# Projection tiles of the delta rule's gate computed between the parts of attention

### What does this kernel compute?

```python
h = rms_norm(x, norm_mix_g[l])                       # (1024, 1024)
proj = jnp.einsum('bsd,de->bse', h, w_in[l])
a_q, a_k, a_v, d_qkv, d_z, d_beta, d_alpha = jnp.split(proj, splits, axis=-1)
a_out = chunked_band_attention(a_q, a_k, a_v, ...)   # 8 heads of 64; own chunk of 64 + 8 before it
a_out = rms_norm(a_out, attn_out_norm_g[l])
d_q, d_k, d_v = jnp.split(jax.nn.silu(causal_depthwise_conv(d_qkv, conv_w[l])), 3, axis=-1)
o = gated_delta_rule(d_q, d_k, d_v, d_beta, d_alpha, ...)   # 4 heads of 128, chunks of 64, one state
o = rms_norm(o, dn_out_norm_g[l]) * jax.nn.silu(d_z)        # z is the gate
x = x + jnp.concatenate([a_out, o], axis=-1) @ w_out[l]
h = rms_norm(x, norm_ffn_g[l])
x = x + (jax.nn.silu(h @ w_gate[l]) * (h @ w_up[l])) @ w_down[l]
```

### What was edited?

The four gate tiles leave the projection phase. Their 192 matmuls run six at a time inside the 32 units of attention (`z_fill`), between a unit's transposes and the values of the unit before; their sums use bank 7, and a half tile is copied out after every 24. The silu of all four tiles is one instruction after attention. HT must now live through attention, so attention's own tiles (BIAS, SX, PT) move onto the tiles of the delta rule's q, k and v: q and v are stored to DRAM beside k, and come back through two-deep rings (QR, VR) with the other rings. The solve's tiles move, and it may begin before the last key tile's norm. The last tile projected before attention is now the last value tile, and its transpose falls into attention. The result of the values product moves from bank 7 into bank 6, beside the transposes of the fifth key tile, with two more waits.

```diff
 FREE0 = 1
 USED0 = 2
+
+
+
+FILL = 6
+Z_BANK = 7
+Z_HALVES = 8
+HALF_MM = 24
+Z_SPLITS = {10: 2, 18: 3}
 
 NPF = NF // 2
 GATE, UP = 0, 1
...
@@ -215,8 +219,11 @@
             [("pad_pre", [P, K0 + 1, T], F32), ("GR", [P, 2, NHD, P], F32), ("BR", [P, 2, NHD, P], F32),
              ("DD", [P, 2, NHD, P], F32), ("pad_mid", [P, 2, T], F32), ("NLP", [P, NHD, P], F32), ("EX", [P, NHD, P], F32),
              ("INP", [P, NHD, P], F32), ("KNP", [P, NHD, P], F32)],
-            [("pad_inv", [P, Z0, T], F32), ("LB", [P, BLOCK, BLOCK], F32), ("pad_vt", [P, T], F32),
-             ("TMP", [P, BLOCK, BLOCK], F32), ("YB", [P, BLOCK, BLOCK], F32)],
+            [("pad_inv", [P, DV0 + 2, T], F32), ("TMP", [P, BLOCK, BLOCK], F32), ("YB", [P, BLOCK, BLOCK], F32),
+             ("LB", [P, BLOCK, BLOCK], F32)],
+            [("pad_att", [P, DQ0, T], F32), ("BIAS", [P, 6, KEYS], F32), ("SX", [P, 2 * UNITS, KEYS], F32),
+             ("PT", [P, 2, 2 * KEYS], F32)],
+            [("pad_ring", [P, DV0 + 2, T], F32), ("QR", [P, 2, NHD, P], F32), ("VR", [P, 2, NHD, P], F32)],
             [("pad_uv", [P, 3 * KT, T], F32), ("UV1", [P, 2, HALF], F32)],
             [("pad_wx", [P, 3 * KT + 1, T], F32), ("WX", [P, RING - 4, 2, HALF], F32R)],
             [("pad_hb", [P, KT, T], F32), ("HB1", [P, 8, HALF], F32)],
...
@@ -402,7 +411,7 @@
             first = 8 * s * P
             return slice(first, first + unit_of(v)[2] * P)
 
-        PV_COLS = slice(28 * P, 29 * P)
+        PV_COLS = slice(26 * P, 27 * P)
 
         def main(v):
             return min(unit_of(v)[2], 4)
@@ -427,7 +436,8 @@
             return tile[:, i:i + 1]
 
         def bias_of(pair):
-            return BIAS0[:, :, :] if pair == 0 else BIAS[:, 2 * pair - 2:2 * pair, :]
+            home = 2 * (pair % 3)
+            return BIAS[:, home:home + 2, :]
 
         def turned(v, first, n):
             return PT[:, v % 2, first * P:(first + n) * P]
...
+                sp.wait_ge(S["qd"], m + 1)
+                sp.dma_start(pre[m, QD_AT].rearrange("p (h c) -> p h c", c=P), PROJ[:, DQ0:DQ0 + NHD, tokens(m)]
+                             ).then_inc(S["keys_out"], 16)
+
+            def values_store(sp, m):
+
+                sp.wait_ge(J["free"], SQ0 + FREE0)
+                sp.dma_start(pre[m, V_AT].rearrange("p (h c) -> p h c", c=P), PROJ[:, DV0:DV0 + NHD, tokens(m)]
+                             ).then_inc(S["values_out"], 16)
 
             def solved_store(sp):
 
@@ -556,6 +575,9 @@
                 sp.wait_ge(S["solve"], 2 * BLOCK)
                 for m in range(NT):
                     blocks_store(sp, YB, solved, m)
+                sp.wait_ge(S["solve"], 2 * BLOCK + 1)
+                for m in range(NT):
+                    blocks_store(sp, TMP, solved_t, m)
 
...
+            def bias_load(sp, pair):
+                sp.dma_start(bias_of(pair), bias_rows[pair].rearrange("s p c -> p s c")).then_inc(bias_in if pair < NPAIR - 1 else bias_last_in, 16)
 
             def ring_load(sp, m):
 
@@ -578,7 +603,9 @@
                 load(KN, pre[m, KN_AT], ring_in)
                 ge(sp, S["new_mm"], m - 1)
                 load(UT, solved[m], ring_in)
+                load(VR, pre[m, V_AT], ring_in)
                 ge(sp, S["out_mm"], m - 1)
+                load(QR, pre[m, QD_AT], state_in)
                 ge(sp, S["kv_mm"], m - 1)
                 load(IN, pre[m, IN_AT], state_in)
...
+                    if 0 <= j - 9 - FIRST_PRE < NT // 2:
+                        for m in range(2 * (j - 9 - FIRST_PRE), 2 * (j - 8 - FIRST_PRE)):
+                            values_store(sp, m)
...
+                    if j == U_OUT - 3:
+                        sp.wait_ge(ext_out, 32)
+                        sp.wait_ge(S["keys_out"], 48 * NT)
+                        sp.wait_ge(S["values_out"], 16 * NT)
+                        for pair in range(3):
+                            bias_load(sp, pair)
 
                 solved_store(sp)
-                sp.wait_ge(ext_out, 32)
-                sp.wait_ge(split_done, U_OUT)
-                sp.dma_start(bias_of(0), bias_rows[0].rearrange("s p c -> p s c")).then_inc(bias_in[0], 16)
-                sp.wait_ge(unit_used, U_OUT)
-                for pair in range(1, NPAIR):
-                    sp.dma_start(bias_of(pair), bias_rows[pair].rearrange("s p c -> p s c")).then_inc(bias_in[pair], 16)
+                sp.wait_ge(A["biased"], 2 * NT)
+                bias_load(sp, 3)
+                for j in range(U_OUT, U_OUT + 2):
+                    sp.wait_ge(split_done, j - 1)
+                    unit_dma(sp, j, j % 2)
                 sp.wait_ge(S["pre_out"], 32 * NT)
-                sp.wait_ge(S["keys_out"], 32 * NT)
                 sp.wait_ge(S["block_out"], 16 * 4 * NT + 32 * NT * NHD)
+                sp.wait_ge(A["z"], Z_HALVES // 2 + 1)
                 for m in range(2):
                     ring_load(sp, m)
-                sp.wait_ge(A["biased"], 2 * NT)
-                for j in range(U_OUT, U_OUT + 2):
-                    unit_dma(sp, j, j % 2)
                 for j in range(U_OUT + 2, U_OUT + 4):
                     sp.wait_ge(split_done, j - 1)
                     unit_dma(sp, j, j % 2)
...
+                for j in range(2, U_OUT - 2):
                     unit_split(pool, j % 2, j // 2 + 1, j - 1, j + 1)
                     if 0 <= j - 2 - FIRST_PRE < NT:
                         pre_pool(pool, j - 2 - FIRST_PRE)
@@ -849,6 +881,9 @@
                     pool.wait_ge(A["inv"], v + 1)
                     for s in range(2):
                         pool.tensor_scalar(sx(v, s), sx(v, s), stat(row_inv, v, s), None, ALU.mult).then_inc(A["scaled"], 1)
+                    if v in Z_SPLITS:
+                        j = U_TILE + Z0 + Z_SPLITS[v]
+                        unit_split(pool, j % 2, j // 2 + 1, j - 1, j + 1)
                 for k in range(KT):
                     j = U_OUT + k
                     if k == 0:
@@ -969,6 +1004,15 @@
                 eng.wait_ge(A["turned"], turned_count(v, part))
                 ge(eng, A["pv"], v - 1)
 
+            def z_out(act, half):
+
+                z, th = half // 2, half % 2
+                if th == 0:
+                    act.wait_ge(A["z"], z + 1)
+                else:
+                    act.wait_ge(unit_used, U_TILE + Z0 + z + 1)
+                act.activation(PROJ[:, Z0 + z, th * HALF:(th + 1) * HALF], ps[:, Z_BANK, :], ACT.Copy).then_inc(A["z_out"], 1)
+
             def dn_act_new(act, m):
                 act.wait_ge(S["new_mm"], m + 1)
                 ge(act, S["kv_mm"], m)
...
                                    ACT.Copy).then_inc(banks_free, 1)
                     if t == SV0:
                         side_scale(act, SV0 - 1, SV0 - 5, DHA)
-                for t in range(Z0, NPROJ - 1):
-                    act.wait_ge(unit_used, U_TILE + t + 1)
-                    if t == Z0:
-                        act.wait_ge(S["solve"], 2 * BLOCK)
-                    if t == Z0 + 2:
-                        act.wait_ge(S["block_out"], 16 * 4 * NT + 32 * NT * NHD)
-                    act.activation(proj_banks(t), bank_pair(slot_of(t), 4), ACT.Silu).then_inc(banks_free, 1)
-                    if t < Z0 + 2:
-                        act.wait_ge(G["zero"], 32 * NT)
-                        act.wait_ge(S["solve"], 2 * BLOCK + 1)
-                        for m in range(4 * (t - Z0), 4 * (t - Z0) + 4):
-                            blocks_store(act, TMP, solved_t, m)
-
                 for v in range(NV + 2):
                     if v < NV:
                         for s in range(2):
                             att_exp(act, v, s)
-                    if v == 1:
-                        act.wait_ge(unit_used, U_OUT)
-                        act.activation(proj_banks(NPROJ - 1), bank_pair(slot_of(NPROJ - 1), 4), ACT.Copy).then_inc(banks_free, 1)
                     if v % NT == 4 and v > NT:
                         att_square(act, v // NT - 1)
                     if v >= 2:
@@ -1175,9 +1203,11 @@
                         if tail(w):
                             att_copy(act, w, 2)
                             act.activation(turned(w, 8, 2), ps_cols[:, 24 * P:26 * P], ACT.Copy).then_inc(A["pt1"], 1)
-
-                act.wait_ge(banks_free, U_OUT + BANKS0)
-                act.activation(proj_tile(NPROJ - 1), proj_tile(NPROJ - 1), ACT.Silu).then_inc(proj_final, 1)
+                        if FILL * (w + 1) % HALF_MM == 0:
+                            z_out(act, FILL * (w + 1) // HALF_MM - 1)
+
+                act.wait_ge(A["z_out"], Z_HALVES)
+                act.activation(PROJ[:, Z0:Z0 + 4, :], PROJ[:, Z0:Z0 + 4, :], ACT.Silu).then_inc(proj_final, 1)
                 act.wait_ge(A["ao"], NPAIR * NT + AO0)
                 att_square(act, 3)
                 act.wait_ge(A["sums"], 1)
...
@@ -1329,7 +1358,8 @@
             def solve_first(dve):
 
                 dve.wait_ge(G["back"], 32)
-                dve.wait_ge(J["normed"], 16 + FREE0)
```

(114 more changed lines are left out.)

2 lines of the change are left out of this document (removed).

### Where does the old version spend its time?

One profiled execution on the slowest core, in us unless ns is written; L12 is line 12 of the kernel. 1 busy time (PEld: TensorE's weight loads), 2 busy tenths in 40 slices (PEclk: granted clock), 3 DMA queues, 4 the chain that ended last, 5 costly groups with the idle time before them and its releaser, 6 DMA issues.

```text
span 1315.8 us, 18411 instructions
## 1 busy us (share of the span) xinstructions
PE 1286.8 (98%) x6956; PEld 1074.6 (82%) x6956; DVE 745.5 (57%) x1033; ACT 580.9 (44%) x930; POOL 753.9 (57%) x516
## 2 busy tenths in 40 slices
PE   8999999999999989999989999999999999999999
PEld 8888888888878778888877888888888888788887
DVE  5455645535626657745488676565455656354552
ACT  5577645653136664552254332333233324454441
POOL 4332456542239992133086996988788794575541
PEclk9999999999999999999999999999999999999999
DMA  5611355521233005453111443433444337886663
GB/s 209 241 49 32 98 147 145 154 83 48 48 104 123 2 8 158 150 188 117 72 65 64 184 184 153 162 128 142 184 185 182 154 120 244 320 264 209 202 192 144
DMA packets 77807, 186.11 MB, mean 141 GB/s; under 512 B 20680, under 2 KB 24848, under 8 KB 70680
## 3 DMA queue, kind: packets, MB, share of 16 engines
q1 hardware_dynamic: 72144, 180.71, 40.0%
q10 hardware_dynamic: 5576, 4.23, 1.1%
HBM read 130.59 MB, written 56.94 MB: 143 GB/s over the span
## 4 chain that ended last, share of the span: by engine, by line
PE 84%; POOL 4%; DVE 4%; ACT 4%; issue 2%; DMA 1%; SPq 1%; DVEq 0%; POOLq 0%; ACTq 0%
PE ps L2015 31%; PE ps L340 20%; PE ps L2040 13%; PE ps L353 7%; POOL SX L851 3%; PE ps L1846 2%; PE ps L1879 1%; PE ps L1939 1%; PE ps L1861 1%; DMA RAB<-down_t 1%; PE ps L325 1%; PE ps L1827 1%; PE ps L2064 1%; PE ps L1897 1%; PE ps L1888 1%
## 5 line engine op out<-in xcount | busy, mean ns | idle before, releaser
L340 PE MATMUL ps<-HT,SPLIT 128*128 128x512 f32 (+1 forms) x1488 | 328.5, 378 | 2.7 <-DVE HT L318 2.3
L340 PEld LDWEIGHTS ps<-HT,SPLIT 128*128 128x128 f32 x1488 | 264.5, 188 | 52.7 <-DVE HT L318 2.7
L2040 PE MATMUL ps<-S,HI 128*128 128x512 f32 x616 | 189.8, 389 | 1.0 <-POOL S L895 1.0
L895 POOL TENSOR_TENSOR S<-RAB,S 128x512 fp32r<-128x512 f32 x77 | 109.1, 1421 | 92.4 <-ACT S L1066 92.0
L288 POOL CAST SPLIT<-RAW 128x1024 fp32r<-128x1024 f32 x31 | 33.6, 1083 | 186.8 <-PE ps L340 181.9
L2040 PEld LDWEIGHTS ps<-S,HI 128*128 128x128 f32 x616 | 115.6, 188 | 25.2 <-issue 1.4
L1546 DVE TENSOR_TENSOR LO<-RAB,HI 128x512 fp32r<-128x512 f32 x77 | 69.7, 916 | 90.2 <-ACT HI L1063 90.2
L2040 PE MATMUL ps<-S,LO 128*128 128x512 f32 x308 | 119.8, 389 | 0.0
L2015 PE MATMUL ps<-HI,WR 128*128 128x512 f32 x368 | 117.7, 390 | 1.7 <-ACT UV L1031 0.9
L2015 PE MATMUL ps<-S,WR 128*128 128x512 f32 x504 | 117.8, 389 | 0.0
L2015 PE MATMUL ps<-HI,WX 128*128 128x512 f32 x336 | 111.3, 393 | 2.2 <-DVE LO L1439 2.2
(11 more groups left out here) (267 smaller groups left out, 2496.2 us busy)
## 6 DMA issues: line engine op xcount, KB each, us to landing
hidden<-HB SPq DMA_DIRECT2D x11, 1792.0 KB, 6.6
RAB<-hidden SPq DMA_DIRECT2D x77, 256.0 KB, 3.2
RAW<-units SPq DMA_DIRECT2D x37, 512.0 KB, 4.1
RAWG<-w_gate SPq DMA_DIRECT2D x11, 1024.0 KB, 10.7
RAWU<-w_up SPq DMA_DIRECT2D x11, 1024.0 KB, 4.9
RAWD<-w_down SPq DMA_DIRECT2D x11, 1024.0 KB, 8.8
down_t<-RAWD SPq DMA_DIRECT2D x11, 1024.0 KB, 3.8
RAB<-down_t SPq DMA_DIRECT2D x44, 256.0 KB, 3.9
```

The lines of the kernel that those rows point to most:

```text
L340: mm = pe.matmul(ps[:, bank + a // HALF, a % HALF:a % HALF + width], w, right[other][:, k, a:a + width], start=(k == order[0] and part == ...
L895: pool.tensor_tensor(down_b(q, 1), RAB[:, q % RAWS, 1, :], down_b(q, 0).bitcast(F32), ALU.subtract).then_inc(R["b_lo"], 1)
L2040: mm = pe.matmul(ps[:, bank + t, :], down_a(q, part)[:, t * P:(t + 1) * P], down_b(q, other), start=(p == 0 and i in (1, 6, 5, 7) and part ...
```

### How long did it take before?

| | before |
|---|---|
| time, median of 3 runs | 1316.62 us |
| profiled execution's span | 1315.8 us |
| TensorE matmul busy | 1286.8 us (98%) |
| VectorE, ScalarE, GpSimd busy | 745.5, 580.9, 753.9 us |
| projection matmuls (line 340) | 1488, 328.5 us busy |
| GpSimd's division of attention (line 851) | 64, 95.5 us busy, 25.3 us idle before them |
| DMA moved | 186.11 MB |

### Faster or slower?

Change in run time: +1.3%.

| | before | after |
|---|---|---|
| time, median of 4 runs | 1313.88 us (1310.45 to 1316.68) | 1328.87 us (1326.33 to 1333.8) |
| ratio of the runs | | 1.0128, interval 1.0103 to 1.0153 |
| profiled execution's span | 1315.8 us | 1324.6 us |
| the delta rule's first matmul starts at | 492.2 us | 504.0 us |
| projection matmuls (line 340, now 349) | 1488 | 1296, the other 192 are line 1852 |

A forecast was written before the change was run, and what follows sets the result against it. TensorE was taken as the bound, gapless in projection and nearly so in attention. Terms +4 attention, +2 solve, +2 silu, +1 splits, +1 rings, a little less for noise, gave 1324 us, range 1309 to 1337.

The forecast's parts named there:

- Where the gain was to come from: Gate's 192 matmuls cost 42 us wherever they stand; only TensorE's stalls in attention, 10 us in all, can be won.
- a wait for ScalarE's copy: In attention before the change, TensorE's main stall: the copy comes 3.3 us after scores end; the fill hides it.
- The shared bank's wait: Attention's values wait for fifth-tile copies, 3.7 us after scores against 2.8 us of work: 0.9 us in 16 units, some 14 us.
- The late solve: At attention's start, the solve and its copies end about 340 us, first scores want it near 338: +2 us.
- The silu of four tiles in one instruction: After attention, 3 x 1.06 us more ahead of the square the delta rule's start hangs on, some overlapped: +2 us.
- Weight splits and rings: Two weight splits delay GpSimd's division inside attention, 1 to 2 us; the rings' extra loads may cost 1 us.
- attention itself: Attention's stalls won against the shared bank's new wait: wins nothing and may lose 4 us, entered as +4.
- The way by which it might have been faster: In attention, copies come early, bank costs nothing, fill absorbs 10 us of stall; less 4 us elsewhere: 1310 us.
- The two expectations that counted the waits alone: Experiment forecasts for attention's waits: gate matmuls behind the values 1347 to 1351 us; shared bank alone about 1340 us.

### Why the kernel became slower, and why the forecast was right

**The main cause** is a wait that the gate's matmuls brought in by taking a PSUM bank. Their sums need bank 7, so the values product of attention moved into bank 6, beside the transposes of the fifth key tile, and TensorE may write it only when ScalarE has copied those transposes, which happens behind the exponential of a unit further on. The trace after shows 14 such waits of 1.0 us, 14.0 us in all, against a time that rose by 15.0 us in the medians (1313.88 to 1328.87) and by 16.8 us by the ratio of the runs (1.28%). With the same matmuls spread 2 and 10 instead of 6 and 6 over the units without and with a fifth key tile, so that the waits are covered, the time was 1317.59 us, 1.0037 of before: 12 of the 16.8 us gone. With the fifth tile's transposes moved behind the values, and the wait dropped, it was 1320.16 us. With the shared bank put alone into the kernel before, the gate left in the projection, it was 1360.17 us against 1313.61.

**Where the gain was to come from.** The forecast held that the gate's 192 matmuls cost about 42 us wherever they stand, and that only TensorE's stalls in attention can be won. That is right: 10.9 us per head pair of the projection phase turned up inside attention. It took those stalls for 10 us in all, and a wait for ScalarE's copy for the main one. They were smaller and of another kind: the trace before shows 5.7 us of waits, 3.5 of them for GpSimd's division and 1.2 for ScalarE's copies. With 2 and 10 gate matmuls in turn, and no wait left in the steady part, a head pair takes 35.7 us where 26.2 + 10.9 were spent, 1.5 us less, 6 in all.

**The shared bank's wait.** Forecast: values 3.7 us after the scores against 2.8 us of work, 0.9 us in 16 units, some 14 us. Measured: 3.6 to 3.7 us against 2.7, 1.0 us in 14 units, 14.0 us. This step carried the forecast; that the total agrees to a tenth is luck in part, a wait that is a little longer in two units fewer.

**The late solve.** Forecast: the triangular solve on VectorE ends late, its last copy at about 340 us, and costs 2 us. Measured: done at 340.1 us, and TensorE waits 1.4 and 0.5 us for VectorE's copies there.

**The silu of four tiles in one instruction.** Forecast 2 us. VectorE's sum behind it starts 1.6 us later against the delta rule's first matmul, and TensorE's next wait is 1.1 us longer (2.7 us against 1.6). In the kernel before with the shared bank alone, which keeps the silu of one tile there, that wait is 0.8 us, so the silu costs 1.1 to 1.9 us.

**Weight splits and rings.** Forecast 1 to 2 us for two splits inside attention; they show no wait of their own. A wait of 1.2 us for GpSimd comes at the start, behind the split of another gate tile, from 345.25 to 348.73 us. The extra DMA in the delta rule was forecast at 1 us and costs nothing that the traces show: its last seven tiles take 68.0 us (515.08 to 583.06) at 217 GB/s, and took 71.6 before (502.17 to 573.80) at 162 GB/s, with a wait of 2.2 us and a low clock behind it among them.

**What the sum left out.** The terms added to 10 us: 4 for attention, 2 for the solve, 2 for the silu, 1 each for the splits and the rings. The forecast took a little off and came to 1324 us, 7.4 above the 1316.62 known then. Measured 1328.87, inside the range of 1309 to 1337, but 15.0 above a median of before that had come down to 1313.88. So about half of the rise was forecast, and the starting point, 2.7 us too high, hides part of the miss. The term that was mis-sized is attention itself, forecast at +4: the stalls to be won were 6 us and not 10, and attention's beginning was not in the sum except for the solve. There TensorE waits 3.2 us: 2.0 us (1.6 and 0.4) because ScalarE's first exponential stands behind the copy of the last value tile, and 1.2 us for GpSimd, behind the split.

With 2 and 10 gate matmuls in turn, 4.0 us of the loss remain by the medians and 4.9 by the ratio. The beginning (5.1 us of waits with the solve's, 1.4 us of low clock in that trace) and the silu (1.1), less what the fill saves (6), leave 1.6. The granted clock of single executions accounts for more: those with a mean of 0.997 took 1313.61 to 1314.91 us in the kernel before (six) and 1314.60 to 1315.87 with 2 and 10 (three), about 1 us apart. But eight of the 15 executions of before were granted 0.999 or 1.000, and none of the ten with 2 and 10. Whether the change brings the lower clock, by its waits at attention's beginning, or chance does, stays open. No experiment undid the solve's place, the first exponential's or the silu alone; they are read from traces only.

**The way by which it might have been faster**, that the copies come early and the bank costs nothing, is refuted by the 14 waits. In this program order the copies cannot come early: ScalarE does them behind the exponentials of a unit whose scores TensorE has only just finished. Another order on ScalarE was not tried.

### What carries over to other kernels?

Filling an engine's stalls with work from elsewhere is worth the stalls and no more. Count them in the trace first (here 6 us for 42 us of moved matmuls), and then ask what the moved work displaces, such as a PSUM bank. A wait that ends a fixed time after some event costs what is left of that time once the work in between is done, so put the filler in front of the waits: the same filler spread 2 and 10 instead of 6 and 6 was worth 12 us. And look at the first units of the pipeline on their own, since the programs of the other engines may hold leftovers of the earlier phase there.

### What did the runs show of the hardware that was not expected?

Short stalls of TensorE can cost more than their length, because the granted clock may fall behind them. In the kernel after, with 14 stalls of 1.0 us, it stayed at 1.00 through attention. With the gate matmuls behind the values, and stalls of 2.4 us in every other unit, it averaged 0.91 over attention, and the same matmuls kept the engine busy for 22.3 us more on top of 20.9 us of added waits. With the shared bank alone in the kernel before it was 17 us on top of 32. The length of one stall does not settle it: the clock stayed up behind 4 of 14 stalls of 2.4 us, and with 2 and 10 gate matmuls it fell to 0.50 behind stalls of 0.65, 1.34, 0.42 and 0.25 us within 5 us. The two expectations that counted the waits alone came out some 24 and 20 us short. The Trainium skill, "TensorE: Matmul & The Clock Gate", section "Part 1: The HAM clock gate", says that idleness gates the array's clock from 2.4 to 1.2 GHz; the trace agrees, with 0.59 granted over the 4.2 us behind a wait of 2.4 us.

The Trainium skill, "PSUM — Partial Sum Buffer", section "PSUM bank collisions raise a hardware error", says that a TensorE write and a ScalarE read that meet in the same bank and the same 32 partitions raise a hardware error, even where their columns are disjoint. The waits of the shared bank keep the two apart. No run here shows such a collision; what the runs show is the price of avoiding it, 14.0 us of waits in this change.
